# Expert gathers by pairs of heads for four tokens, modulation products inside the wide projection, and qkv weights split one stage ahead

## The edit

Five things are changed.

1. A gather serves four tokens and one pair of heads (4 x 2 x 16 = 128 rows) instead of one token and eight heads. For each of two tiles and four pairs there are 22 gathers (the last of 64 rows), 176 of each table instead of 172. PE turns the ranking of one pair with eight small matmuls (`columns`); the spread takes a table of ones that gives each token 32 partitions; the selection matrix maps 128 rows to four of 32 tokens, in groups of eight gathers. Sums of all four pairs of a tile stay in `pe_acc`.
2. Only pair 0 is ranked ahead of the loop. The next pair's ranking is cut in nine pieces, one behind each of products 1 to 9 of a pair; `columns` stands at step 10, the new indices at step 11. Everything of it is on VectorE, none on POOL. Nine query blocks stand ahead of the loop, seven in its first steps; the token transposes stand behind the fourth query.
3. Values run 12 steps behind and not 32.
4. The modulation sums' matmuls (`turn`) stand inside the next block of the wide projection, four each, and the sums lie in two small buffers.
5. The first qkv weights are loaded at the start of the wide projection into their own buffer and split in its last blocks, and the second ones are loaded there too.

```diff
+LANE = 2 * TOPK
+TOK = P // LANE
+GROUP = BATCH // TOK
...
+        qkv = raw[:].rearrange("p (k n) -> p k n", k=KD)
+        q_in, q_hi, q_lo = (sem("wq_" + x) for x in ("in", "hi", "lo"))
+        mw = [sb(f"md_w{u}", [P, KD, ADA_N])[:] for u in range(NM)]
+        acc = sb("md_acc", [P, 2, 2 * ADA_N])
...
+                    if n == 2:
+                        sp.dma_start(qkv, qkv_weights[0]).then_inc(q_in, 16)
+                sp.wait_ge(q_lo, 1)
+                sp.dma_start(qkv, qkv_weights[1]).then_inc(q_in, 16)
+                sp.wait_ge(q_in, 32)
...
+                def turn(n):
+                    pe.wait_ge(sum_s, 2 * n + 2)
+                    for c in range(2 * ADA_N // P):
+                        mm = nc.tensor.matmul(cols[:, EACH * n + c:EACH * n + c + 1], acc[:, n % 2, c * P:(c + 1) * P], g["one"][:],
+                                              start=True, stop=True)
+                    mm.then_inc(turned_s, 1)
...
+                        if n and c == 0:
+                            turn(n - 1)
                     mm.then_inc(mm_done, 1)
-
-                pe.wait_ge(sum_s, BLOCKS)
-                for c in range((MODS - 2) * KD):
-                    mm = nc.tensor.matmul(cols[:, c:c + 1], acc[:, c * P:(c + 1) * P], g["one"][:], start=True, stop=True)
-                mm.then_inc(turned_s, 1)
...
-                pool.wait_ge(sum_s, BLOCKS)
-                load_ahead(pool, next_s, ahead)
...
+                act.wait_ge(q_in, 16)
+                nc.scalar.activation(first[0][:], qkv, ACT.Copy).then_inc(q_hi, 1)
...
+                        if n >= 2:
+                            dve.wait_ge(turned_s, n - 1)
+                        weigh_rows(nc, link, g["act_c"], [(acc[:, n % 2, m % 2 * ADA_N:(m % 2 + 1) * ADA_N], mw[m % NM]) for m in two])\
                             .then_inc(sum_s, len(two))
-                dve.wait_ge(turned_s, 1)
+                dve.wait_ge(q_hi, 1)
+                nc.vector.tensor_tensor(first[1][:], qkv, first[0][:], ALU.subtract).then_inc(q_lo, 1)
+                dve.wait_ge(turned_s, BLOCKS // 2)
...
-                    if n == 0 or tiles[n - 1][0] != b:
-                        pe.wait_ge(w_lo, b + 1)
+                    if b and tiles[n - 1][0] != b:
+                        pe.wait_ge(w_lo, b)
...
+    NU, NV, LAG = 8, 8, 12
     HALF = D // 2
     STEPS = H // 2
-    PARTS = 4
-    RANK_AT = {8 + 4 * n: divmod(n, PARTS) for n in range(STEPS * PARTS)}
-    TURN_AT = max(RANK_AT) + 2
-
+    CHUNKS = -(-TP // TOK)
+    TPX = CHUNKS * TOK
+    RANKS, NG = 2 * STEPS, 2 * STEPS * CHUNKS
+    FIRST_Q = 9
+    PIECES, SLOTS_AT = 9, 10
+    FINALS_AT, NORM_AT = 24, STEPS * CHUNKS + LAG
...
+    size = lambda b: min(BATCH, TP - b * BATCH)
+    rows = lambda n: LANE * min(TOK, TP - n % CHUNKS * TOK)
+    groups = [(k * CHUNKS + c, k * CHUNKS + min(c + GROUP, CHUNKS)) for k in range(RANKS) for c in range(0, CHUNKS, GROUP)]
+    group_of = {n: q for q, (first, end) in enumerate(groups) for n in range(first, end)}
+    ends = {end - 1: q for q, (_, end) in enumerate(groups)}
+    BLOCKS = len(groups) // RANKS
...
-                for n in range(PT + BATCH):
-                    if n < PT:
-                        pool.wait_ge(idx_s, n // TP + 1)
+                for n in range(NG + LAG):
+                    if n < NG:
+                        pool.wait_ge(idx_s, n // CHUNKS + 1)
                         if n >= NU:
                             pool.wait_ge(dot_s, n - NU + 1)
                         gather(ub[n % NU], n, d["peer_u"], u_in[n % NU])
-                    m = n - BATCH
+                    m = n - LAG
...
+                def columns(k):
+
+                    pe.wait_ge(head_s, k + 1)
+                    if k:
+                        pe.wait_ge(idx_s, k)
+                    for q in range(2):
+                        for a in range(TOK):
+                            mm = MM(slots[a * LANE:(a + 1) * LANE, q, :], res[:, k % 2, q, :], ident[0:TP, a:TPX:TOK],
+                                    start=True, stop=True)
                     mm.then_inc(rt_s, 1)
...
+                    s = one[:, c * TOK:(c + 1) * TOK, :].rearrange("p t l -> p (t l)")
...
+                def add_experts(m):
+                    k, c = divmod(m, CHUNKS)
+                    b, i = divmod(c, GROUP)
+                    pe.wait_ge(ws_s, group_of[m] + 1)
+                    pe.wait_ge(v_in[m % NV], 16 * (m // NV + 1))
+                    if m == 0:
+                        pe.wait_ge(qcp_s, NR)
+                    if m == STEPS * CHUNKS:
+                        pe.wait_ge(out_s, 1)
+                    for half in range(2):
+                        at = slice(half * HALF, (half + 1) * HALF)
+                        mm = MM(acc[b * BATCH:b * BATCH + size(b), at], wsel[group_of[m] % 2][0:rows(m), i, 0:size(b)],
+                                vb[m % NV][0:rows(m), at], start=(k % STEPS == 0 and i == 0),
+                                stop=(k % STEPS == STEPS - 1 and m in ends))
+                    mm.then_inc(vmm_s, 1)
+
+                for n in range(FIRST_Q):
+                    query(n)
+                    if n == 3:
+                        turn_tokens()
                 pe.wait_ge(one_s, 1)
-                pe.wait_ge(xl_s, 4)
-                for n in range(PT + BATCH):
-                    if n == TURN_AT:
-                        pe.wait_ge(gate_s, 1)
-                        pe.wait_ge(idx_s, 1)
-                        slots(1)
-                    if n < PT:
+                for n in range(NG + LAG):
+                    k, c = divmod(n, CHUNKS)
+                    if n == 0:
+                        columns(0)
+                        pe.wait_ge(xl_s, 4)
+                    elif c == SLOTS_AT and k + 1 < RANKS:
+                        columns(k + 1)
+                    if n < NG:
                         spread(n)
+                    if FIRST_Q + n < NR:
+                        query(FIRST_Q + n)
+                    elif FIRST_Q + n == NR:
+                        scores(NR - 1)
                     if 0 <= n - FINALS_AT < len(finals):
                         final(n - FINALS_AT)
-                    if n == BATCH:
-                        pe.wait_ge(fcp_s, len(finals))
-                    m = n - BATCH
-                    if m >= 0:
-                        b, i = place[m]
-                        size, first = batches[b][1], batches[b][0] % TP
-                        pe.wait_ge(ws_s, b + 1)
-                        pe.wait_ge(v_in[m % NV], 16 * (m // NV + 1))
-                        if m == TP:
-                            pe.wait_ge(out_s, 1)
-                        for half in range(2):
-                            at = slice(half * HALF, (half + 1) * HALF)
-                            mm = MM(y[first:first + size, at], wsel[b % 2][:, i, 0:size], vb[m % NV][:, at],
-                                    start=(i == 0), stop=(i == size - 1))
-                        mm.then_inc(vmm_s, 1)
+                    if n >= LAG:
+                        add_experts(n - LAG)
...
+                A(one[:], ident[0:TP, 0:TPX].unsqueeze(2).broadcast_to([TP, TPX, LANE]), ACT.Copy).then_inc(one_s, 1)
+                for n in range(FIRST_Q):
+                    query(n)
+                    if n == 4:
+                        for half in range(4):
+                            at = slice(half % 2 * HALF, (half % 2 + 1) * HALF)
+                            act.wait_ge(tr_s, half + 1)
+                            A(xh[:, half // 2, at], turned(half), ACT.Copy).then_inc(xh_s, 1)
+                weigh(0)
...
+                def rank(k, piece):
+
+                    if piece < 2:
+                        parts(k, piece)
+                    if piece == 2:
+                        parts(k, 2)
+                        parts(k, 3)
+                    if piece == 3:
+                        pair_sums()
+                        sums(0)
+                    if piece == 4:
+                        sums(1)
+                    if piece == 5:
+                        sums(2)
+                        sums(3)
+                        differences()
+                    if piece == 6:
+                        find_keys()
+                    if piece == 7:
+                        take_keys()
+                    if piece == 8:
+                        finish(k)
+
+                def experts(k):
+                    dve.wait_ge(rt_s, k + 1)
+                    V.tensor_copy(gateT[:, k * CHUNKS:(k + 1) * CHUNKS], slots[:, 1, :])
+                    V.tensor_copy(idxT[:, k * CHUNKS:(k + 1) * CHUNKS], slots[:, 0, :]).then_inc(idx_s, 1)
...
+                def select(q):
+                    first, end = groups[q]
+                    at, n = slice(first, end), end - first
+                    dve.wait_ge(gelu_s, q + 1)
+                    dve.wait_ge(idx_s, q // BLOCKS + 1)
```

(20 more changed lines are left out.)

332 lines of the change are left out of this document (135 added, 197 removed).

## The program it belongs to

```python
def peer_ffn(h, wq, sub_keys, u_tab, v_tab):              # per block of tokens
    q = (xt @ wq).reshape(T, 8, 2, 128)                   # 8 heads, two halves
    s = einsum('thcd,hckd->thck', q, sub_keys)            # 128 keys per half
    s1, i1 = top_k(s[:, :, 0], 16); s2, i2 = top_k(s[:, :, 1], 16)
    cand = s1[..., :, None] + s2[..., None, :]            # 256 pair sums
    top, pos = top_k(cand, 16); idx = (i1 * 128 + i2)[pos]
    gate = softmax(top)
    act = gelu(einsum('td,thkd->thk', xt, u_tab[idx]))    # 128 rows of 4 KB per token
    return einsum('thk,thkd->td', gate * act, v_tab[idx]) # 128 more
```

## The kernel as it stood

| | us |
|---|---|
| median of the runs | 1643.53 |
| profiled execution, in all | 1648.13 |
| its span, slowest core (0) | 1646.4 |
| spans of the other cores | 1627.2 to 1644.0 |
| mean granted TensorE clock, cores | 0.856 to 0.866 |

### Its profile

The page is one execution under the profiler, slowest core; times in us unless marked ns, Lnnn a source line. Parts: engine busy times, 40 slices in busy tenths (PEclk is TensorE's granted clock), DMA queues, the critical chain, the costliest instruction groups (busy, mean ns, idle before and its releaser), DMA issues. The chain is left out here.

```text
span 1646.4 us, 25391 instructions; the slowest of 8 cores (1627.2 to 1646.4 us)
## 1 busy us (share of the span) xinstructions
PE 1289.4 (78%) x10460; PEld 908.9 (55%) x10460; DVE 887.4 (54%) x1758; ACT 274.8 (17%) x526; POOL 618.3 (38%) x570
## 2 busy tenths in 40 slices
PE   6369989969973213788885987577998889999896
PEld 4369989969762113788875987353333323333221
DVE  3556611144449999677853338676774333544311
ACT  3200011122435523122212021000000000000000
POOL 2410000000026873177611003345665555666441
PEclk8579979989985555899997977566999999999998
DMA  8255410124231000000002622669999999999983
GB/s 260 82 167 192 179 52 26 52 83 151 88 122 66 1 19 1 2 4 4 3 3 91 220 83 87 207 196 305 316 327 331 325 325 333 324 327 332 338 281 140
DMA packets 73459, 265.29 MB, mean 161 GB/s; under 512 B 11060, under 2 KB 13684, under 8 KB 69376
## 3 DMA queue, kind: packets, MB, share of 16 engines
q0 software_dynamic: 52704, 200.83, 36.8%
q1 hardware_dynamic: 18944, 62.51, 11.5%
q10 hardware_dynamic: 1696, 0.33, 0.1%
HBM read 262.41 MB, written 1.23 MB: 160 GB/s over the span
## 5 line engine op out<-in xcount | busy, mean ns | idle before, releaser
L2247 DVE SCALAR_TENSOR_TENSOR pe_p<-pe_u,pe_xb 128x1024 f32<-128x1024 f32 x172 | 209.0, 1220 | 252.7 <-issue 221.5
L2076 PE MATMUL pe_acc<-pe_v,pe_ws 128*32 128x512 f32 (+1 forms) x688 | 323.5, 603 | 27.6 <-DMA pe_v<-in_peer_v,pe_idxT 22.8
L1962 POOL DMA_INDIRECT pe_u<-in_peer_u,pe_idxT x172 | 165.2, 960 | 181.1 <-DVE pe_p L2247 144.0
L1962 POOL DMA_INDIRECT pe_v<-in_peer_v,pe_idxT x172 | 162.4, 944 | 83.7 <-PE pe_acc L2076 41.2
L2035 PE MATMUL pe_xb<-pe_x_hi,pe_one 86*128 86x512 f32 x344 | 165.9, 482 | 21.3 <-DVE pe_p L2247 21.3
L2076 PEld LDWEIGHTS pe_acc<-pe_v,pe_ws 128*32 128x32 f32 (+1 forms) x688 | 62.9, 107 | 212.7 <-issue 211.1
L2035 PEld LDWEIGHTS pe_xb<-pe_x_hi,pe_one 86*128 86x128 f32 x344 | 71.8, 209 | 157.5 <-DVE pe_p L2247 121.0
L2036 PE MATMUL pe_xb<-pe_x_lo,pe_one 86*128 86x512 f32 x344 | 148.7, 432 | 0.0
L794 POOL TENSOR_TENSOR fv<-wide,op_rw_cols 128x896 f32<-128x896 f32 x4 | 9.5, 2384 | 280.6 <-POOLq L92 280.1
L300 PE MATMUL wp_ps<-h_hi,wp_wh 128*128 128x372 f32 (+1 forms) x216 | 74.1, 343 | 33.5 <-DVE wp_wl L391 33.5
L300 PE MATMUL qp_ps<-qp_wh,h_hi 128*128 128x256 f32 (+1 forms) x320 | 91.1, 285 | 5.5 <-DVE qp_wl L477 5.5
(11 more groups left out here) (416 smaller groups left out, 2413.9 us busy)
## 6 DMA issues: line engine op xcount, KB each, us to landing
np_w<-in_w_narrow SPq DMA_DIRECT2D x25, 512.0 KB, 3.8
md_w<-in_ada_w POOLq DMA_DIRECT2D x10, 1024.0 KB, 9.7
en_w<-in_ada_w SPq DMA_DIRECT2D x8, 1024.0 KB, 14.2
ps_w<-in_peer_wq SPq DMA_DIRECT2D x16, 512.0 KB, 3.9
raw<-in_ada_w POOLq DMA_DIRECT2D x6, 1024.0 KB, 7.5
raw<-in_w_qkv SPq DMA_DIRECT2D x5, 1024.0 KB, 5.0
wp_w<-in_w_wide SPq DMA_DIRECT2D x9, 512.0 KB, 10.0
x_all<-in_xT SPq DMA_DIRECT2D x8, 559.0 KB, 10.5
```

The lines of the kernel that those rows point to most:

```text
L1962: pool.indirect_dma_start(out=rows[:], out_offset=None, in_=table, in_offset=bass.IndirectOffsetOnAxis(ap=idxT[:, n:n + 1], axis=0))\
L2076: mm = MM(y[first:first + size, at], wsel[b % 2][:, i, 0:size], vb[m % NV][:, at], start=(i == 0), stop=(i == size - 1))
L2247: V.scalar_tensor_tensor(prod[n % 2][:], ub[n % NU][:], 1.0, xb[n % 2][:], ALU.mult, ALU.mult, accum_out=dots[:, n:n + 1]).then_inc(dot_s, 1)
```

## Measured

The edit saved 2.8% of the run time.

The changed kernel takes 1603.25 us (median of 4 runs, 1599.34 to 1654.32) where the kernel before took 1643.15: ratio 0.972, 95% interval 0.966 to 0.978. A third series gave the same, 0.972 [0.969, 0.976]. The means that give the ratio are 1598.7 and 1644.5, so the kernel is 46 us faster, of the 50.5 that the prediction's sum gave; the two medians are 40 apart.

A forecast was written before the change was run, and what follows sets the result against it. TensorE and the DMA bind the gather stage almost equally, with time lost at both ends; TensorE's sum decides. From 1648.1, gather stage -44.5 and wide projection -6 give 1597.6, less 4.6: 1593; own range 1580 to 1606, with rivals 1566 to 1627.

The forecast's parts named there:

- First gather: Start of the gather stage: with one pair ranked first, the first gather goes out at 1000, 42.4 us earlier.
- Start of the loop: First gather to first value rows: seven queries to 1030, then 13 us of steps 7 to 11, values from 1043.
- I take nothing: Seven queries in the loop's first steps: up to 21 us more at the lower clock, priced at zero.
- Loop: Value steps 12 to 175: 164 x 2.95 = 484 us, plus 5, 5, 3 and 24, ending at 1564 before the tail.
- the pairs' waits: Step 10 of each pair: TensorE waits for VectorE's ranking of the next pair, 6 x 4 = 24 us, range 12 to 36.
- clock falls at each wait: Rival for the loop: two slow steps after each of seven pair waits, 33 us, 1626 in all; chance 0.17.
- DMA alone: Rival for the gather stage: pair waits hidden, the DMA sets the end, last add 1562 not 1586, 1569; chance 0.16.
- Wide projection: Wide projection and start of the next stage: together 6 us less, range -12 to 0.
- early load of 1 MB: Start of the wide projection: first qkv weights requested on a full DMA cost block 1 3.2 us.
- eight turns: Blocks of the wide projection: the 64 128x1 matmuls moved there cost 10.4 us at most, 7 if quicker.
- Issues held up by ranking: Rival for the loop: VectorE's ranking stops POOL's gather issues, at most 17 us, 1610; chance 0.03.
- No early gathers: Rival for the gather stage: VectorE binds the loop, gathers don't come forward, only the tail's gain stays, 1638; chance 0.05.

The follow-up runs named there:

- third series: The changed kernel run again without edit, against the kernel before: 1606.3 us, ratio 0.972 [0.969, 0.976].
- second series: The changed kernel run again without edit, against the kernel before: 1600.0 us, ratio 0.970 [0.964, 0.975].

## Review

### Why the prediction was right, and where it was not

The forecast was 1593, the range 1566 to 1627, "faster" at 0.89; the time is 1603. The path was as forecast. Several of its terms were off, in both directions, and that they cancel is luck: on core 0 the start of the loop took 9.6 us more than the sum had, while the time to the first gather took 4.5 less and the loop 10 less.

*First gather.* The sum gave 38.4 us behind the first query; it was 33.9. The term that was off is the query: 3.35 us each by the earlier trace rows, 2.77 in the changed kernel. That clock was a matter of the core. In the third series two cores of the changed kernel had it, and there the sum came out to the tenth: 38.4 and 38.5. The kernel before, core 0 and then core 5, the same operations in the same window:

```profile
962.00:985.00 23.00, 23.00 (x128) 23.00 (x128) 7.34 (x39) 3.22 (x11) 0.00 (x0) 0.76 0.41 125
```

```profile
962.00:985.00 23.00, 23.00 (x169) 23.00 (x168) 20.69 (x90) 4.89 (x18) 6.22 (x6) 1.00 0.59 191
```

TensorE is full in both, but gets 0.76 on one core and 1.00 on the other. In this kernel, from 8 to 24 us behind each core's first query, the clock is 0.81 on cores 0 to 3 and 1.00 on cores 4 to 7. Reading a second core would have shown that 3.35 is no property of a query. The Trainium skill (TensorE: Matmul & The Clock Gate, Seeing it yourself) describes a limiter that takes a whole die to 13/16 of the clock. The 0.81 of cores 0 to 3 agrees with it in size; that it takes whole dies, two other traces do not show: with the wide projection alone changed it was cores 0, 1, 4 and 5 that showed 3.35, and in the third series cores 0 and 1.

*Start of the loop.* 43 us, measured 44 to 53. On the four cores of the second die it is right to within 3.5 us. The step that failed on core 0 is "I take nothing" for the queries behind the gathers: I had priced their clock and forgotten that their weights come over the queues that the gathers now fill (4.4 us). The clock cost something too: two of the seven took 3.76 and 4.26 us and not 2.50.

*Loop.* 543 us forecast from first value to last sum, 537 on core 4. The terms of core 4, each as the excess over 2.96 us in its timeline, against the sum's: 162 whole steps 480 (164, 484); the first values at the lower clock and the last spread 5 (5); residual and gains 5.8 (5); the first half's sum 4.3 (3); the pairs' waits 15.6 (24); DMA late 5.4 (2); tail 20.9 (20). The mis-sized term is the pairs' waits: five and not six are paid, since in the steps lengthened by the residual's matmuls VectorE is done in time, and each is 2.16 us, with 1.6 of a clock dip behind three of the five. The prediction took 4 each; those with a dip cost 3.8, the others 2.2. The rival "clock falls at each wait" had priced two steps at 2.35 each for every wait, and it was one step at 1.6 in three cases.

*Which bound sets the end.* The prediction let TensorE's sum decide and gave the DMA 1562 against 1586. The runs show them equal in the stretch from first value to last sum: 531 us with a quarter of the DMA's work gone, 535 with half the value matmuls gone, 533 without the pairs' waits, 531 to 537 with all of it. So the rival "DMA alone" (1569) had the right mechanism beside TensorE's, and too low a floor. It left out the query weights that are still fetched behind the first gather (an estimate: four loads of 0.524 MB, 6.4 us at 327 GB/s), and it kept the DMA full to the end, where the window 1480 to 1555 of core 4 shows 0.81: 14 us in which the last value gathers wait for a free buffer, the last of them until 1542.8.

*Wide projection.* The sum had the next stage's first matmul 4.1 us earlier and 1.9 more from its clock behind it, -6 in all. Measured are 9.0 at that matmul on core 0 and 6.1 in the mean of the cores, and at the first query 12.8 and 7.2. Two terms were priced too high, both in one direction. The early load of 1 MB was to cost block 1 3.2 us; VectorE's first product starts at 105.04 against 105.11, so it cost nothing there. The eight turns were to cost 10.4, or 7 if they were quicker; TensorE's last projection matmul moved from 214.82 to 219.6, by 4.8. On the core from which it was read the sum was 5 us off at this point, and that the mean of the cores comes close to 6 is in part luck.

*Rivals that did not come.* Issues held up by ranking: 125 value gathers of the loop take 935 ns each in the mean, against 936 to 951, but the 125 gathers of u beside them 987. The mean hides a few long ones. Core 4, POOL and VectorE:

```profile
1144.15 1.70 POOL L1972 DMA_INDIRECT pe_u<-in_peer_u,pe_idxT  x1 [0.78 <-DVE pe_p L2258]
1143.82 1.22 DVE L2201 TENSOR_TENSOR ps_pick<-ps_paf,ps_c_iota 86x1024 f32<-86x1024 f32 x1
```

A gather that is issued while this operation of `find_keys`, or the one of `take_keys` (L2207), runs takes 1.70 or 1.38 us and not 0.94. So the hold-up is real, as the Trainium skill (SBUF — State Buffer, SBUF: two separate sides) states for some operations of VectorE; it is 9 us in 15 issues on this core, none of them on TensorE's path, and so the 17 us do not come. The kernel before had it too (11 issues over 1.05 us on core 0): the prediction compared means, and these don't show it. "No early gathers" is refuted by the first gather at 982.77.

*The slowest core.* By its terms core 0 should have gained 50.5 us; it gained 62.3 (1646.4 to 1584.1). The first sentence of the prediction lets the slowest core stand for all. Over the executions of the two later series that holds nearly: the slowest core gained 49.8 and 46.1, the mean core 50.2 and 50.0. But it holds by two errors against each other. On cores that are not late the time from first query to last sum is 609 to 619 us, where the sum has 624; and late cores, which the sum does not have, need up to 647 in the third series. A window of such a core, core 7 in the third series, to be read beside 321 to 327 GB/s on core 4 above:

```profile
1300.00:1400.00 100.00, 86.19 (x249) 29.18 (x248) 62.76 (x156) 8.01 (x12) 55.93 (x56) 0.91 0.94 287
```

What makes two neighbouring cores late is not settled. The kernel with a quarter of the gathers left out had no late core in its profile, but neither had the one with the turn two steps later, at a DMA share of 1.00. The Trainium skill (SBUF — State Buffer, A bandwidth-pool intuition that's wrong) puts two cores on one HBM stack of 716 GB/s; by that figure a pair that asks for 2 x 327 = 654 (an estimate) is below it. Sharing in pairs fits that neighbours are late together, but no run here separates it from other causes, and it doesn't explain cores 4 and 5 in the second series, which were late at a clock of 0.82.

### What to carry to other kernels

When two resources are each nearly full, take work off each of them in turn before believing in one bound: here either relief alone gave nothing in the stretch, and a removed wait was replaced by another at once. What did pay was the time at the two ends: 40 to 49 us of 50 for the earlier first gather on cores that are not late (about 35 in the slowest core's time), and some 22 for a lag of 12 instead of 24. A relief should be checked for being one: a quarter fewer rows in each gather relieved nothing. A price from one core's rows, a clock above all, should be read on a second core. And a mean over issues or over cores can hide the few long ones, so look at single rows before excluding a hold-up, and at many executions before saying that the cores lie further apart.

### What the chip showed that I had not expected

With value matmuls over 96 partitions, TensorE's clock was at 1.00 for 85 us, fell to 0.50 in the step of one wait of 1.8 us and stayed there for 679 us with TensorE busy 197 of 200, on all eight cores; over 128 partitions the same wait costs one slow step at most. That kernel took 327 us more. A full TensorE got 0.76 on one core and 1.00 on another in the same window of the same execution. A DMA that is saturated with gathers moves 321 to 327 GB/s in the windows of core 4, and down to 269 (core 3 of the first profile, 1200 to 1300) on late cores; a gather of 96 rows kept it as busy as one of 128. A gather issued during one VectorE operation took 1.70 us and not 0.94. And 1 MB more on the queues did not delay the modulation loads that VectorE waits for (its first product starts at 105.04 after, 105.11 before).
